# Third block's MLP: the down projection in 28 pairs, by seven block products instead of eight

### Which function is being tuned?

```python
D_MODEL = 1024; SEQ = 512; CTX_LEN = 256; D_FF_2 = 4 * D_MODEL

def _mlp(h, w1, w2):                     # w1 [1024, 4096], w2 [4096, 1024]
    return jnp.square(jax.nn.relu(h @ w1)) @ w2

def second_block(x, c, ctx, c_ctx, ada_w, ada_b, ...):
    for i in range(DEPTH):
        # modulation of the layer: one product of a vector with ada_w[i], for c and for c_ctx
        sx1, cx1, gx1, sx2, cx2, gx2 = jnp.split((cond_x @ ada_w[i] + ada_b[i])[:, None, :], N_MOD, axis=-1)
        ...
        x = x + gx2 * _mlp(_modulate(_rms(x, norm_mlp_g[i]), sx2, cx2), mlp_w1[i], mlp_w2[i])
        if not last:
            ctx = ctx + gc2 * _mlp(_modulate(_rms(ctx, norm_mlp_g[i]), sc2, cc2), mlp_w1[i], mlp_w2[i])
```

### Which lines change?

The hidden tiles 0 to 27 are taken in seven groups of four, and in each group the output in four pairs of tiles. For one pair, the 4 x 2 blocks of the weight and the hidden tiles (two halves of 384 columns) form a two by two block product. It is computed as seven products with sums and differences of blocks (Winograd's form of Strassen's method) instead of eight: 7 x 2 x 3 = 42 matmuls of 384 columns where there were 48. VectorE makes four combined blocks of the weights (4 instructions of 256 columns for each pair) and of the hidden tiles (4 of 384 columns, twice a group). ScalarE and GpSimd split them as well as the plain ones: seven blocks for each pair where there were eight tiles of weights for each job. Three products share a bank of PSUM that goes on accumulating; VectorE reads it after each of the seven products and adds it to the residual, by the gate, and the next product into that bank waits for this read. A pair has one weight load, as one job had. The hidden tiles 28 to 31 are multiplied as before, in 8 down jobs of 24 matmuls. Jobs now come as 4 up jobs and 4 pairs in turn. The modulation is computed inside the up jobs, one to three loads a job. The loop of the phase is written out.

```diff
+S_GROUPS = 7
+def seven_product_jobs():
+    found = [("up", t) for t in range(8)]
+    for g in range(S_GROUPS):
+        found += [("down", 4 * g + d) for d in range(4)]
+        found += [("up", t) for t in ((28, 29), (30, 31))[g - 5] if g >= 5] if g >= 5 else [("up", 8 + 4 * g + u) for u in range(4)]
+    return found
...
+S_ORDER = [("P1", 0), ("P7", 0), ("P6", 0), ("P2", 0), ("P4", 0), ("P5", 0)]
+for _d in range(1, 4):
+    S_ORDER += [("P1", _d), ("P7", _d), ("P3", _d - 1), ("P6", _d), ("P2", _d), ("P4", _d), ("P5", _d)]
+S_ORDER.append(("P3", 3))
+S_PRODUCTS = {"P1": (0, 0, 0), "P7": (3, 5, 2), "P6": (4, 4, 0), "P2": (1, 1, 1), "P4": (2, 6, 2), "P5": (5, 3, 0), "P3": (6, 2, 0)}
+S_TARGETS = {"P1": (0, 0), "P7": (1, 1), "P6": (1, 0), "P2": (0, 0), "P4": (1, 0), "P5": (1, 1), "P3": (0, 1)}
+S_OPENS = ("P1", "P7", "P2")
+S_CLOSES = ("P3", "P4", "P2")
...
-    h = mlp(2, 40, h, True, ada=144)
+    add("s_mlp", len(S_JOBS), 2, "u", 40, ctx=True, gate=5)
+    adas.append(NADA)
+    add("down", KT, 2, "h", h, nk=4, ctx=True, group=S_GROUPS, last=True, gate=5)
+    h += 4
...
+        HF = at("HF", [4, TC], A_Y + 12 * KB)
+        HCh = at("HCh", [7, 2, HALF_TC], A_B, F32R)
+        HCl = at("HCl", [7, 2, HALF_TC], A_B + 21 * KB, F32R)
+        WHU = at("WHU", [2, 8, 2, P], A_W, F32R)
+        WLU = at("WLU", [2, 8, 2, P], A_W + 16 * KB, F32R)
+        SS4 = [at("SS40", [4, 2, P], A_B + 42 * KB), at("SS41", [4, 2, P], A_T)]
+        TT4 = at("TT4", [4, HALF_TC], A_T)
...
+            def s_mlp_pool():
+                def pair_low(q):
+                    j, slot = down_job(q), pair_slot(q)
+                    pool.wait_ge(S("s_raw_hi"), again("s_raw_hi", q + 1))
+                    pool.tensor_tensor(WLU[:, slot, 0:3], RAW[:, j % 2, 0:6].rearrange("p (a b) n -> p a b n", b=2),
+                                       WHU[:, slot, 0:3].bitcast(F32), ALU.subtract).then_inc(S("s_raw_lo"), 1)
+                    pool.wait_ge(S("hi_done"), j + 1)
+                    pool.tensor_tensor(WLU[:, slot, 3:7], SS4[q % 2][:], WHU[:, slot, 3:7].bitcast(F32), ALU.subtract)\
+                        .then_inc(S("lo_done"), 1)
+                def combined_low(g, i):
+                    pool.wait_ge(S("s_comb_hi"), again("s_comb_hi", 2 * g + i + 1))
+                    pool.tensor_tensor(HCl[:, 3:7, i], TT4[:], HCh[:, 3:7, i].bitcast(F32), ALU.subtract).then_inc(S("s_comb_lo"), 1)
...
+                def pair_hi(q):
+                    g, d = divmod(q, 4)
+                    j, slot = down_job(q), pair_slot(q)
+                    if d >= 2:
+                        act.wait_ge(S("pe_job"), j - 1)
+                    elif g == 6:
+                        act.wait_ge(S("pe_job"), (up_job(29) if d else down_job(23)) + 1)
+                    else:
+                        act.wait_ge(S("pe_job"), up_job(4 * g + 5 + 2 * d) + 1)
+                    raw_landed(act, j)
+                    act.activation(WHU[:, slot, 0:3], RAW[:, j % 2, 0:6].rearrange("p (a b) n -> p a b n", b=2), ACT.Copy)\
+                        .then_inc(S("s_raw_hi"), 1)
+                    act.wait_ge(S("s_weights"), again("s_weights", q + 1))
+                    act.activation(WHU[:, slot, 3:7], SS4[q % 2][:], ACT.Copy).then_inc(S("hi_done"), 1)
...
+                def combined_hi(g, i):
+                    if g and i == 0:
+                        act.wait_ge(S("pe_job"), down_job(4 * g - 1) + 1)
+                    hidden_ready(act, 4 * g + 2 * i)
+                    act.activation(HCh[:, 0, i], HF[:, 2 * i, 0:HALF_TC], ACT.Copy)
+                    hidden_ready(act, 4 * g + 2 * i + 1)
+                    act.activation(HCh[:, 1:3, i], HF[:, 2 * i + 1].rearrange("p (h n) -> p h n", h=2), ACT.Copy)\
+                        .then_inc(S("s_tile_hi"), 1)
+                    act.wait_ge(S("s_comb"), again("s_comb", 2 * g + i + 1))
+                    act.activation(HCh[:, 3:7, i], TT4[:], ACT.Copy).then_inc(S("s_comb_hi"), 1)
...
+            def s_mlp_pe(p):
+                def product(q, name):
+                    g, d = divmod(q, 4)
+                    unit, comb, role = S_PRODUCTS[name]
+                    if name == "P1":
+                        pe.wait_ge(S("s_raw_lo"), again("s_raw_lo", q + 1))
+                        if d >= 2:
+                            pe.wait_ge(S("s_read"), again("s_read", s_read_count(g, "P3", d - 2)))
+                        elif g:
+                            pe.wait_ge(S("s_read"), again("s_read", s_read_count(g - 1, "P3", d + 2)))
+                        if d == 0:
+                            pe.wait_ge(S("s_tile_lo"), again("s_tile_lo", 2 * g + 2))
+                            pe.wait_ge(S("s_comb_lo"), again("s_comb_lo", 2 * g + 2))
+                            pe.wait_ge(S("bank_read"), up_job(28 if g == 6 else 4 * g + 6) + 1)
+                    elif name == "P7":
+                        pe.wait_ge(S("lo_done"), down_job(q) + 1)
+                    elif name != "P2":
+                        pe.wait_ge(S("s_read"), again("s_read", s_read_count(g, {"P6": "P1", "P4": "P7", "P5": "P6", "P3": "P5"}[name], d)))
+                    slot = pair_slot(q)
+                    for k in range(2):
+                        for m, (w, x) in enumerate(((WHU, HCh), (WHU, HCl), (WLU, HCh))):
+                            mm = pe.matmul(s_bank(q, role), w[:, slot, unit, k], x[:, comb, k], start=k == 0 and m == 0 and name in S_OPENS,
+                                           stop=k == 1 and m == 2 and name in S_CLOSES, skip_group_check=True)
+                    mm.then_inc(S("pe_job" if name == "P3" else "s_prod"), 1)
+                for n, (kind, t) in enumerate(S_JOBS):
+                    if kind == "down":
+                        g, d = divmod(t, 4)
+                        for name, e in S_ORDER[:-1]:
+                            if (e == d and name != "P3") or (name == "P3" and e == d - 1):
+                                product(4 * g + e, name)
+                        continue
+                    if t < 2:
+                        continue
+                    behind = S_JOBS[n - 1][0] == "down"
+                    pe.wait_ge(S("lo_done"), up_job(t) + 1)
+                    if behind:
+                        pe.wait_ge(S("s_read"), again("s_read", s_read_count(S_JOBS[n - 1][1] // 4, "P4", 2)))
+                    else:
+                        pe.wait_ge(S("bank_read"), up_job(t - 2) + 1)
+                    for k in range(KT):
+                        if t < 4:
+                            pe.wait_ge(S("u_ready"), p["fill"] + k + 1)
+                            pe.wait_ge(S("uc_ready"), p["fill"] - 32 + k + 1)
+                        for m, (w, x) in enumerate(((WH, Uh), (WH, Ul), (WL, Uh))):
+                            for dst, c in zip(halves(p, t), (0, HALF_TC)):
+                                mm = pe.matmul(dst, w[:, t % 4, k], x[:, k, c:c + HALF_TC], start=k == 0 and m == 0,
+                                               stop=k == KT - 1 and m == 2)
+                        if behind and k == 1:
+                            product(S_JOBS[n - 1][1], "P3")
+                    mm.then_inc(S("pe_job"), 1)
...
+            def s_mlp_dve():
+                def hidden(t):
+                    u = t % 4
+                    dve.wait_ge(S("s_relu"), again("s_relu", t + 1))
+                    x, c = (SB[t][:, 0:T], SB[t][:, T:TC]) if t < 2 else (PAIR[t % 2][:, P:P + T], PAIR[t % 2][:, P + T:P + TC])
+                    for w, (part, cols) in enumerate(((x, slice(0, T)), (c, slice(T, TC)))):
+                        ins = dve.scalar_tensor_tensor(out=HF[:, u, cols], in0=part, scalar=BSUM[:, t, w:w + 1] if t < 2 else 0.0,
+                                                       in1=HF[:, u, cols], op0=ALU.add if t < 2 else ALU.max, op1=ALU.mult)
+                    ins.then_inc(S("early_done" if t < 2 else "bank_read"), 1)
+                def combined(g, i):
+                    at_least(dve, S("s_comb_lo"), again("s_comb_lo", 2 * g + i))
+                    if g and i == 0:
+                        dve.wait_ge(S("lo_done"), down_job(4 * g - 1) + 1)
+                    hidden_ready(dve, 4 * g + 2 * i)
+                    hidden_ready(dve, 4 * g + 2 * i + 1)
+                    (b11, b12), (b21, b22) = ([HF[:, 2 * i + r, c:c + HALF_TC] for c in (0, HALF_TC)] for r in range(2))
+                    at = steps.mark(dve.tensor_tensor(TT4[:, 0], b12, b11, ALU.subtract))
+                    dve.tensor_tensor(TT4[:, 2], b22, b12, ALU.subtract)
+                    dve.wait_ge(S("dve_step"), at)
+                    link(dve.tensor_tensor(TT4[:, 1], b22, TT4[:, 0], ALU.subtract))
+                    dve.tensor_tensor(TT4[:, 3], b21, TT4[:, 1], ALU.subtract).then_inc(S("s_comb"), 1)
+                def tile_low(g, i):
+                    dve.wait_ge(S("s_tile_hi"), again("s_tile_hi", 2 * g + i + 1))
```

(226 more changed lines are left out.)

107 lines of the change are left out of this document (103 added, 4 removed).

### What does the profiler show before the change?

One profiled execution on the slowest core, in us unless ns is written; L12 is line 12 of the kernel. 1 busy time (PEld: TensorE's weight loads), 2 busy tenths in 40 slices (PEclk: granted clock), 3 DMA queues, 4 the chain that ended last, 5 costly groups with the idle time before them and its releaser, 6 DMA issues.

```text
span 2772.3 us, 37404 instructions
## 1 busy us (share of the span) xinstructions
PE 2734.1 (99%) x14030; PEld 2357.1 (85%) x14030; DVE 1579.7 (57%) x2371; ACT 1056.7 (38%) x1717; POOL 1132.0 (41%) x557
## 2 busy tenths in 40 slices
PE   7999999999999999999999999999999999999999
PEld 5887788888777788887999999999998877888887
DVE  7757577865465589996424516645563577432111
ACT  4334533334465533334223413121333348433222
POOL 3542654445522644445322423332335233344443
PEclk9999999999999999999999999999999999999999
DMA  7450255552521255553111123333332131123232
GB/s 278 161 201 23 92 187 192 197 174 93 179 69 53 89 193 187 197 172 101 59 61 61 54 84 121 123 121 137 122 114 76 61 103 59 64 97 99 91 99 91
DMA packets 91992, 328.32 MB, mean 118 GB/s; under 512 B 10308, under 2 KB 11076, under 8 KB 91720
## 3 DMA queue, kind: packets, MB, share of 16 engines
q1 hardware_dynamic: 87552, 312.21, 33.2%
q10 hardware_dynamic: 4296, 14.17, 1.6%
HBM read 322.67 MB, written 2.10 MB: 117 GB/s over the span
## 4 chain that ended last, share of the span: by engine, by line
PE 60%; DVE 2%; POOL 1%; issue 1%; ACT 0%; DVEq 0%; ACTq 0%
PE pair L1776 28%; PE pair L1778 19%; PE bank L1778 4%; PE pair L1588 1%; PE bank L1621 1%; PE pair L1604 1%; PE bank L1588 1%; PE pair L1956 1%; PE bank L1706 1%; PE bank L1561 0%; PE pair L1561 0%; PE bank L1541 0%; DVE UF L2576 0%; DVE ADA L2100 0%; DVE pair L2099 0%
## 5 line engine op out<-in xcount | busy, mean ns | idle before, releaser
L629 POOL TENSOR_TENSOR WL<-RAW,WH 128x1024 fp32r<-128x1024 f32 x388 | 975.2, 2514 | 1452.5 <-ACT WH L907 732.9
L982 ACT ACTIVATE WH<-RAW 128x1024 fp32r<-128x1024 f32 x212 | 223.2, 1053 | 370.4 <-PE pair L1776 162.1
L2284 DVE SCALAR_TENSOR_TENSOR XT<-pair,GATE,XT 128x512 f32 (+1 forms) x116 | 87.0, 750 | 335.7 <-PE pair L1778 190.9
L2103 DVE CUSTOM_DVE_ANT_0 ADA<-ADA,CB 128x1024 f32<-128x1024 f32 x112 | 209.2, 1870 | 110.3 <-DMA ADA<-in_ast 107.6
L907 ACT ACTIVATE WH<-RAW 128x1024 fp32r<-128x1024 f32 x176 | 185.3, 1054 | 130.2 <-DMA RAW<-in_wst 64.3
L1776 PE MATMUL pair<-Uh,WH 128*128 128x384 f32 x832 | 214.7, 338 | 0.0
L1776 PE MATMUL pair<-Uh,WL 128*128 128x384 f32 x832 | 211.1, 334 | 0.0
L1776 PE MATMUL pair<-Ul,WH 128*128 128x384 f32 x832 | 211.1, 334 | 0.0
L1778 PE MATMUL pair<-Hh,WH 128*128 128x512 f32 x432 | 168.5, 390 | 2.2 <-DVE Hl L750 2.2
L1778 PE MATMUL pair<-Hl,WH 128*128 128x512 f32 x432 | 168.1, 389 | 0.0
L1778 PE MATMUL pair<-Hh,WL 128*128 128x512 f32 x432 | 168.1, 389 | 0.0
(11 more groups left out here) (488 smaller groups left out, 6264.3 us busy)
## 6 DMA issues: line engine op xcount, KB each, us to landing
RAW<-in_wst SPq DMA_DIRECT2D x390, 512.0 KB, 3.5
ADA<-in_ast SPq DMA_DIRECT2D x192, 512.0 KB, 4.6
NB<-in_nbias ACTq DMA_DIRECT2D x8, 768.0 KB, 4.4
XT<-in_xt SPq DMA_DIRECT2D x8, 256.0 KB, 13.1
STRIP<-in_strip ACTq DMA_DIRECT2D x8, 256.0 KB, 2.6
CB<-in_cb ACTq DMA_DIRECT2D x4, 512.0 KB, 4.2
out_xt<-XT SPq DMA_DIRECT2D x8, 256.0 KB, 2.0
VN<-VN ACTq DMA_DIRECT2D x4, 384.0 KB, 4.5
```

The source lines that it names most:

```text
L629: pool.tensor_tensor(WL[:, s4], RAW[:, s2], WH[:, s4].bitcast(F32), ALU.subtract)\
L982: act.activation(WH[:, c % 4], RAW[:, c % 2], ACT.Copy).then_inc(S("hi_done"), 1)
L2103: dve.tensor_tensor_reduce(tile, tile, cb[:, 0], 1.0, 0.0, ALU.mult, ALU.add, AD[:, u, 0:1])\
L2284: ins = dve.scalar_tensor_tensor(out=flat(XT[:, ds(jl, 1)]), in0=bank[:], scalar=gate_of(jl), in1=flat(XT[:, ds(jl, 1)]), op0=ALU.mult, op ...
```

### How fast was the old version?

| what | value |
|---|---|
| median of 3 runs | 2773.38 us (2773.23 to 2775.41) |
| profiled execution, span | 2772.3 us |
| PE busy | 2734.1 us (99%) |
| DVE (VectorE) busy | 1579.7 us (57%) |
| ACT (ScalarE) busy | 1056.7 us (38%) |
| POOL (GpSimd) busy | 1132.0 us (41%) |
| matmuls, and weight loads | 14030 each |

### Faster or slower?

The kernel now needs 1.6% more time.

| | before | after |
|---|---|---|
| median | 2774.07 us (4 runs) | 2817.6 us (4 runs, 2815.95 to 2818.89) |
| span of the profiled execution | 2772.3 us | 2814.8 us |
| matmuls | 14030 | 13862 |
| DVE busy | 1579.7 us | 1759.2 us |
| POOL busy | 1132.0 us | 1243.5 us |

The ratio is 1.0156, with a 95% interval from 1.0142 to 1.0171: slower by 43.5 us. The 168 matmuls are gone, and yet the stage is longer. The first matmul of the norm behind it starts at 2070.60 us in the trace of before and at 2109.74 us in that of after, 39 us later, where 168 x 0.173 = 29 us less were to be expected: 68 us have come into the stage. (The other 4 of the 43.5 us come behind it, where the granted clock of the kernel after stands at 0.83 from 2100 to 2120 us.)

A forecast was written before the change was run, and what follows sets the result against it. The prediction took TensorE to bound the third block's MLP: 2773.4 us, less 29.0 for 168 matmuls spared, plus 16 of idle TensorE, gives 2760 us, between 2745 and 2780, with a 0.70 chance of faster.

The forecast's parts named there:

- 168 matmuls less are 29.0 us less: MLP of the third block: 42 matmuls for 48 in 28 pairs, each 0.173 us, wholly on TensorE's path, saving 29.0 us.
- VectorE has some 355 us of work in 452: Same stage: reads 137, weight sums 46, hidden sums 31, low parts 21, squares 39, modulation 79 us, some 355 in 452.
- the waits for GpSimd are extra: VectorE, held by GpSimd, comes late to a group's first reads and to P1's read: 2 to 3 us a group, 16 in all.
- The clock: TensorE in the third block's MLP: the clock is full, so its time is its number of matmuls, at 0.173 us each.
- The strongest way to the other side: GpSimd waits saturate VectorE: 1.2 us lost per pair, another 1 per group, 41 us in all, 2785 us; slower had 0.16.
- the sums for up jobs (8 to 10 us in 8.3): Up jobs with two modulation sums, GpSimd busy over half the stage: 8 to 10 us of VectorE work in 8.3.

### Why was the prediction wrong?

The forecast was 2760 us, between 2745 and 2780, with 0.70 for faster; measured were 2817.6 us, where before it was 2774.1. The cause of the outcome is VectorE's load in the up jobs: the sums for the modulation of the fourth block, together with the time for which VectorE is held by GpSimd's subtractions, no longer fit there, so TensorE waits at the head of each group of four pairs (a pair makes two output tiles from four hidden tiles, with 42 matmuls for the 48 of an old down job) and its clock falls. Without the modulation the changed kernel took 2768.35 us, 49 us less, and was 0.2% faster than before. With the modulation whole and GpSimd's subtractions cut to an eighth it took 2774.4 us, 43 us less. In the old form of the stage, sums cut to 8 of 1024 columns changed nothing (2774.1 us).

- **That 168 matmuls less are 29.0 us less, all on the path, as long as TensorE bounds the stage:** the count held (14030 to 13862), the condition did not. The stage ended 39 us later, so 68 us came against the 29.
- **That VectorE has some 355 us of work in 452, from its rows:** a read of 384 columns took 0.616 us (0.61 estimated), a sum of 256 columns 0.414 undisturbed. But 79 us of the 355 are 64 modulation sums at 1.23 us, the time of an undisturbed one. From 1540 to 2100 us of the changed kernel they took 118.8 us. And the load was judged over the stage. In four up jobs in a row VectorE worked for 28.95 of 31.7 us and waited for GpSimd for 2.4 more (19.8 of 20 us of work in the fullest stretches); in the four pairs behind them it worked for 26.3 of 35.8. It cannot bring work of the one forward into the other, since it takes its work in order and a product must be there to be read. The rows of before would have told of the length of the sums; there the same 64 took 137.6 us, 2.15 us each:

```profile
L2103 DVE CUSTOM_DVE_ANT_0 ADA<-ADA,CB 128x1024 f32<-128x1024 f32 x32 | 71.0, 2219 | 5.0 <-DMA ADA<-in_ast 4.2 <-DVE CT L2289 0.3
L2099 DVE CUSTOM_DVE_ANT_0 AJ<-ADA,CB 128x1024 f32<-128x1024 f32 x16 | 40.6, 2540 | 4.5 <-DMA ADA<-in_ast 2.3 <-DVE CT L2289 1.7 <-DVE MOD L2115 0.5
L2100 DVE CUSTOM_DVE_ANT_0 ADA<-ADA,CB 128x1024 f32<-128x1024 f32 x16 | 26.0, 1626 | 0.0
```

- **That the waits for GpSimd are extra, and with the backlog cost 2 to 3 us of idle TensorE a group, 16 in all:** this is the step that failed. The mechanism was right, from one row: an instruction of VectorE with two operands in SBUF stood until a subtraction on GpSimd was over. The term was mis-sized about fourfold: in place of 16 us, 68 came into the stage. The waits of TensorE that the trace lists are 44.7 us. By the start times of the stage's matmuls, counted beyond the pace of 0.173 us, it is 47.6 us in long waits, 13.7 in the slower pace at half clock and 5.9 in short waits. Behind it stands what GpSimd costs VectorE, which the forecast did not add up. From 1620 to 2100 us, 41 of the modulation sums took 2.07 us in the mean for 1.22, which is 0.85 x 41 = 35 us, and two of the eight kinds of block sums add 12 x (1.751 - 0.546) = 14.5 and 26 x (0.860 - 0.414) = 11.6 us: over 60 us in all, and 13.3 us of waits by semaphores beside them.
- **The clock was left out of the sum.** The forecast wrote that it is full and let it stay so. It fell to half in the long idle stretches (0.50 in that of 6.1 us) and stayed there for some microseconds of work; with TensorE kept busy by matmuls without use in the same places, 12.8 us came back (2804.8 us). The page "TensorE: Matmul & The Clock Gate" of the Trainium skill tells, in its section "HAM oscillation — how this bites in real kernels", of waits between tiles that let the clock fall, so that the next tile starts slow; the traces here agree.
- **The strongest way to the other side, 2785 us by waits on GpSimd that saturate VectorE,** named the right thing, and its 41 us of idle time are close to the 44.7 measured. The half clock behind them, some 13 us, and the short waits in the pairs, some 6, were not in it. A chance of 0.16 was too little for it: the sums for up jobs (8 to 10 us in 8.3) stood in the forecast itself.

Two reliefs gave nearly the same: the sums cut short 2775.9 us, GpSimd's subtractions cut to an eighth 2774.4 us. So it is not one of the two but both in one queue, the work of the modulation sums and the waits for GpSimd. Where the sums stand in the up jobs made no difference: with none in the last up job ahead of a group, 2817.9 us, TensorE waited the same 44.7 us, more of them before up jobs and fewer before products.

Without modulation the change still gave 5.6 us and not 29. Of the 23 us missing, 12.3 are waits that the trace lists: 4.5 before the last group, 3.9 for the first reads, 2.9 at the norm behind the shortened down jobs, 1.0 at their start. At most 3.6 are the clock. 6.1 are short waits inside the pairs, of 0.1 to 0.2 us each, seen in the start times of matmuls; with GpSimd's subtractions cut to an eighth, and the modulation left in, they were 0.8 us. Whether both reliefs together would bring the 29 us was not tested.

### What carries over to other kernels?

A method that spares matmuls by sums and more reads shifts work to the vector engine, and is to be judged job by job: compare VectorE's work with TensorE's time in the tightest job, not over the stage. Take the duration of a side task from rows where it meets the same neighbours (2.15 us here) and not from its undisturbed minimum (1.2 us). And to the idle time that comes out add what the clock costs behind it, from a trace that has such stretches: here some 13 us on 45 us of idle time.

### What did the runs show of the hardware?

- VectorE instructions with one operand in PSUM kept their time beside a busy GpSimd (616 ns for 384 columns in the changed kernel, and the same with the subtractions cut to an eighth), those with both in SBUF did not (a sum of 1024 columns: 1.22 us alone, 4.38 us when begun behind a subtraction of 3.51 us).
- The granted clock fell some 2 us into an idle stretch of 6.1 us and came back some 6 us after the first matmul behind it. Matmuls of 384 columns, each with a weight load, started every 0.32 us at half clock and every 0.173 at full: less than twice as slow.
- A matmul that starts up to 0.16 us late leaves no idle time of TensorE in the trace, since a record of 334 ns is longer than the 173 ns to the next one's start; such waits show only in the start times (6.1 us in 46 places of the kernel without modulation).
